# Layer norms taken tile by tile inside an output projection

## The edit

The statistics of x_mix move into the last ten steps of the projection: the first half row of a tile in the steps of the third column block, the second half in those of the last. In the last five steps the post norm of the tile before, and its statistics for the second norm, are put behind each step. The second norm of tile 0 stands in step 17 and writes a buffer of its own, xn_first. ScalarE has one root per tile for the post norm (roots 3, 4, 6, 7, 8), one for tile 0's second norm (5) and one for the other tiles' (9), in place of three; it modulates tile 0 between roots 6 and 7.

```diff
--- before.py
+++ after.py
@@ -67,7 +67,7 @@
 FILLS = [POSITION.count(p) for p in range(RING)]
 
 
-N_STD = 7
+N_STD = 11
 N_MOD = 24
 N_COL = 6
 N_HT = 20
@@ -215,6 +215,7 @@
         otmp, t = at("otmp", [2, 256], t)
         assert t <= f_at
         mT_lo, _ = at("mT_lo", [KC, T], z_at, F32R)
+        xn_first, _ = at("xn_first", [1, D], f_at)
         mT_hi, _ = at("mT_hi", [KC, T], q_at, F32R)
         gate1, _ = at("gate1", [2, D], tmp_at + 3840)
 
@@ -873,7 +874,7 @@
                                          w_hi[:, c, :], w_lo[:, c, :], c == 0, c == KC - 1)
                         last.then_inc(out_full, 1)
 
-                ln_turn(1, xn2, [0])
+                ln_turn(1, xn_first, [0])
 
 
                 pe.wait_ge(hT_ready, layer_at(l, N_HT, 12))
@@ -1230,11 +1231,13 @@
                     act.wait_ge(out_full, layer_at(l, N_OUT, 5 * (g - 13)))
                     slot_hi(g)
 
-                root(3, NT)
-                root(4, 1)
+                for k, t in ((3, 0), (4, 1), (5, 0), (6, 2)):
+                    root(k, t + 1, t)
                 act.wait_ge(mod_ready, layer_at(l, 2, 2))
                 modulate(1, [0])
-                root(5, NT, 1)
+                root(7, 4, 3)
+                root(8, 5, 4)
+                root(9, NT, 1)
 
 
                 for j in range(4):
@@ -1362,7 +1365,7 @@
                 weight_hi(NB - 2, 0)
                 gelu(NB - 1)
                 weight_hi(NB - 1, 1)
-                root(6, NT)
+                root(10, NT)
 
 
         @block.vector
@@ -1384,12 +1387,12 @@
                 def root_wait(k):
                     dve.wait_ge(std_ready, layer_at(l, N_STD, k + 1))
 
-                def statistics(src, tiles=range(NT)):
+                def statistics(src, tiles=range(NT), all_of=None):
 
                     for t in tiles:
                         for h in range(2):
                             nc.vector.bn_stats(stats[:, t, h, :], src[:, t, 512 * h:512 * h + 512])
-                    aggregate(tiles)
+                    aggregate(tiles if all_of is None else all_of)
 
                 def aggregate(tiles=range(NT)):
                     a, e = tiles[0], tiles[-1] + 1
@@ -1636,28 +1639,38 @@
                     k, t = j // 5, j % 5
                     s = 0 if t == 0 else 1
                     cols = slice(256 * k, 256 * k + 256)
+                    if j == 15:
+                        dve.wait_ge(ln1_rows, 16 * (l + 1))
                     dve.wait_ge(out_full, layer_at(l, N_OUT, j + 1))
                     tt(otmp[:, j % 2, :], bank(j % 4, 0, 256), gate1[:, s, cols], ALU.mult)
                     dve.drain()
                     stt(x_mix[:, t, cols], x_mix[:, t, cols], ALPHA, otmp[:, j % 2, :], ALU.mult, ALU.add).then_inc(out_done, 1)
                     if j in (4, 9):
                         slot_lo(13 + (j + 1) // 5)
-                dve.drain()
-                dve.wait_ge(ln1_rows, 16 * (l + 1))
-                statistics(x_mix)
-                inverse_root(3)
-
-                post_norm(x_mix, lnr, [0])
-                dve.drain()
-                statistics(x, [0])
-                post_norm(x_mix, lnr, [1])
-                inverse_root(4, [0])
-                normalise(0, xn2[:, 0, :]).then_inc(xn_ready, 1)
-                post_norm(x_mix, lnr, [2, 3, 4])
+                    if k == 2:
+                        nc.vector.bn_stats(stats[:, t, 0, :], x_mix[:, t, 0:512])
+                    if k == 3:
+                        dve.drain()
+                        nc.vector.bn_stats(stats[:, t, 1, :], x_mix[:, t, 512:1024])
+                        aggregate([t])
+                        if t == 2:
+                            inverse_root(5, [0])
+                            normalise(0, xn_first[:, 0, :]).then_inc(xn_ready, 1)
+                        if t >= 1:
+                            inverse_root((3, 4, 6, 7)[t - 1], [t - 1])
+                            post_norm(x_mix, lnr, [t - 1])
+                            dve.drain()
+                            for h in range(2):
+                                nc.vector.bn_stats(stats[:, t - 1, h, :], x[:, t - 1, 512 * h:512 * h + 512])
+                        if t == 1:
+                            aggregate([0])
+                last = NT - 1
+                inverse_root(8, [last])
+                post_norm(x_mix, lnr, [last])
                 dve.drain()
                 others = range(1, NT)
-                statistics(x, others)
-                inverse_root(5, others)
+                statistics(x, [last], others)
+                inverse_root(9, others)
                 for t in others:
                     normalise(t, xn2[:, t, :]).then_inc(xn_ready, 1)
 
@@ -1893,7 +1906,7 @@
                     for h in range(2):
                         nc.vector.bn_stats(stats[:, t, h, :], x[:, t, 512 * h:512 * h + 512])
                 aggregate()
-                inverse_root(6)
+                inverse_root(10)
                 dve.wait_ge(ln2_rows, 16 * (l + 1))
                 post_norm(x, lnr2, range(NT)).then_inc(layer_done, 1)
                 dve.drain()
```

## The computation

```python
def trunk_layer(x, mod, lp, rope, ctx_kv):
    sh1, sc1, g1, sh2, sc2, g2 = jnp.split(mod, 6, axis=-1)
    h = layer_norm(x) * (1.0 + sc1) + sh1
    mix, own_kv = token_mixer(h, lp, rope, ctx_kv)      # ends in (...) @ lp['w_out']
    x = layer_norm(DEEPNORM_ALPHA * x + g1 * mix, lp['ln_g'][0], lp['ln_b'][0])
    h = layer_norm(x) * (1.0 + sc2) + sh2
    x = layer_norm(DEEPNORM_ALPHA * x + g2 * peer_ffn(h, lp), lp['ln_g'][1], lp['ln_b'][1])
    return x, own_kv

def peer_ffn(h, lp):
    ...
    q = (x @ lp['peer_wq']).reshape(t, PEER_HEADS, 2, PEER_HALF)
    sc = jnp.einsum('thpd,hpnd->thpn', q, lp['peer_subkeys']).astype(jnp.float32)
    sv, si = lax.top_k(sc, PEER_TOPK)
    ...
```

## Where the time went without the edit

| what | value |
|---|---|
| time, median of 3 | 4914.27 us (4909.06 to 4917.3) |
| the profiled execution | 4920.49 us, its span 4918.4 us |
| TensorE matmuls busy | 4086.6 us, 83% of the span |
| VectorE busy | 3532.8 us, 72% |
| ScalarE busy | 1394.9 us, 28% |
| share of the last chain: VectorE, TensorE, GpSimd | 33%, 31%, 12% |
| granted TensorE clock, mean | 0.919 of full speed |

### Its profile

The page is one execution under the profiler, slowest core; times in us unless marked ns, Lnnn a source line. Parts: engine busy times, 40 slices in busy tenths (PEclk is TensorE's granted clock), DMA queues, the critical chain, the costliest instruction groups (busy, mean ns, idle before and its releaser), DMA issues.

```text
span 4918.4 us, 65605 instructions
## 1 busy us (share of the span) xinstructions
PE 4086.6 (83%) x23446; PEld 3535.2 (72%) x23446; DVE 3532.8 (72%) x6319; ACT 1394.9 (28%) x1979; POOL 1831.1 (37%) x1075
## 2 busy tenths in 40 slices
PE   6889899724499999999877989987335999999996
PEld 5856789413389888988767658874235898889885
DVE  2417223699989999999942261246998999999998
ACT  3236111212233332333232351112113333323331
POOL 1100000000078777887622000000001887778774
PEclk9989899858799999999988999988678999999998
DMA  5320121203399999999843101111134999999996
GB/s 209 120 83 4 62 78 69 77 0 111 115 382 404 389 395 368 403 390 395 334 178 133 57 31 54 75 61 69 34 111 152 396 402 386 393 369 404 391 398 254
DMA packets 326708, 1074.51 MB, mean 218 GB/s; under 512 B 25376, under 2 KB 123728, under 8 KB 275856
## 3 DMA queue, kind: packets, MB, share of 16 engines
q0 software_dynamic: 151168, 552.73, 29.0%
q1 hardware_dynamic: 75536, 464.03, 24.0%
q10 hardware_dynamic: 99840, 55.58, 3.8%
HBM read 1012.72 MB, written 59.51 MB: 218 GB/s over the span
## 4 chain that ended last, share of the span: by engine, by line
DVE 33%; PE 31%; POOL 12%; DVEq 9%; issue 8%; DMA 4%; ACT 2%; ACTq 0%; SPq 0%
PE PS L574 10%; POOL got_a L549 6%; POOL got_b L549 6%; DVE acc L1820 6%; PE PS L583 5%; PE PS L584 5%; PE PS L585 5%; DVE ring_lo L1790 4%; DVE ohB L1771 3%; DVEq L1812 3%; DVE spare L1820 2%; DMA ring<-weights 2%; DVEq L1797 2%; PE PS L578 2%; PE PS L746 2%
## 5 line engine op out<-in xcount | busy, mean ns | idle before, releaser
L549 POOL DMA_INDIRECT got_a<-u_rows,sidx x256 | 436.6, 1706 | 1772.8 <-DMA gate_matrix<-stg 1677.6
L1265 ACT CAST ring_hi<-ring 128x2048 fp32r<-128x2048 f32 x256 | 489.6, 1913 | 1259.4 <-DMA ring<-weights 1259.4
L583 PE MATMUL PS<-hT_hi,ring_hi 128*128 128x384 f32 x2048 | 687.2, 336 | 8.9 <-DVE ring_lo L1790 8.9
L585 PE MATMUL PS<-hT_hi,ring_lo 128*128 128x384 f32 x2048 | 687.0, 335 | 0.0
L584 PE MATMUL PS<-hT_lo,ring_hi 128*128 128x384 f32 x2048 | 686.3, 335 | 0.0
L583 PE MATMUL PS<-ring_hi,W_hi 128*128 128x512 f32 x1536 | 609.0, 396 | 63.7 <-DVE W_lo L1806 63.7
L584 PE MATMUL PS<-ring_lo,W_hi 128*128 128x512 f32 x1536 | 606.0, 395 | 0.0
L585 PE MATMUL PS<-ring_hi,W_lo 128*128 128x512 f32 x1536 | 605.7, 394 | 0.0
L1790 DVE TENSOR_TENSOR ring_lo<-ring,ring_hi 128x2048 fp32r<-128x2048 f32 x256 | 585.1, 2286 | 0.0
L549 POOL DMA_INDIRECT got_b<-u_rows,sidx x256 | 448.0, 1750 | 136.7 <-issue 72.5
L549 POOL DMA_INDIRECT got_b<-v_rows,sidx x256 | 418.4, 1634 | 151.5 <-DVE acc L1820 80.9
(11 more groups left out here) (274 smaller groups left out, 8327.7 us busy)
## 6 DMA issues: line engine op xcount, KB each, us to landing
ring<-weights SPq DMA_DIRECT2D x392, 1024.0 KB
G<-gate_matrix SPq DMA_DIRECT2D x128, 384.0 KB
gate_matrix<-stg ACTq DMA_DIRECT2D x10, 4096.0 KB, 15.9
gate_matrix<-stg ACTq DMA_DIRECT2D x2, 3584.0 KB, 17.4
x_wait<-x POOLq DMA_DIRECT2D x2, 2560.0 KB, 22.7
x_mix<-x_wait ACTq DMA_DIRECT2D x2, 2560.0 KB, 9.1
lnr<-lnrows POOLq DMA_DIRECT2D x4, 1024.0 KB, 4.9
got_a<-u_rows,sidx POOLq DMA_INDIRECT x256
```

The costliest lines, as they stand in the source:

```text
L549: pool.indirect_dma_start(out=got[n % GB], out_offset=None, in_=u_rows[:, :] if phase % 2 == 0 else v_rows[:, :], in_offset=bass.IndirectO ...
L583: mm(out, a_hi, b_hi, start=first, stop=False)
L585: return mm(out, a_lo, b_hi, start=False, stop=final)
L1265: nc.scalar.copy(ring_hi[s][:, :], ring[:, s, :]).then_inc(hi_ready, 1)
```

## On the chip

The edit hardly moved the run time (-0.35%).

The changed kernel takes 4895.99 us, the median of 6 runs (4890.65 to 4904.38). The kernel before takes 4914.42 us in its 6 runs. The ratio is 0.9965, with a 95% interval of 0.9955 to 0.9975: 18 us less, between 12 and 22. In a second set of runs (the fifth experiment) the ratio was 0.9965 again (0.9951 to 0.9979).

A forecast was written before the change was run, and what follows sets the result against it. The prediction took the serial chain of norms behind each layer's output projection as the bound: xn 15 us earlier, 12 us per layer left after the query copies, 24 us over two layers, giving 4890.5 us, range 4882 to 4902.

The forecast's parts named there:

- The tail is on the path: Behind each layer's last projection product, a serial chain sets the end; TensorE is busy only 1.97 of 21.00 us.
- xn of tile 0 comes 15 us earlier: Second layer, behind the projection: tile 0's normalised xn is ready at about 3296.3 instead of 3311.3 us.
- The four PSUM banks suffice while VectorE lags: Last four projection columns: VectorE, needing about 7 us a tile, falls behind TensorE but still takes the results in time.
- Part is lost because the copies of the queries stand behind the last root: ScalarE copies tile 0's queries only after its last root, so the 15 us earlier start leaves 12 us per layer.
- After it everything moves along: Behind the query copies, all later work, including TensorE's 56.26 us of queries, shifts earlier by the 12 us per layer.
- The size: Whole kernel: two layers at 12 us each give 24 us less, so 4890.5 us.
- The clock in the long queries does not fall: TensorE's long queries, after the tail, keep about their 0.95 clock and do not stay at the tail's 0.61.
- The rival: Long queries left at clock 0.61 take 81 us instead of 52, kernel near 4948 us; any slower result had chance 0.03.

The follow-up runs named there:

- the fifth experiment: Both kernels run again with no edit, for second traces: before 4912.22 us, changed 4895.34 us, ratio 0.9965 (0.9951 to 0.9979).

## Review

### Why the prediction held, and where it was off

The main cause of the measured gain of 18 us (4914.42 to 4895.99, ratio 0.9965, 0.9955 to 0.9975) is that the chain of tile 0's norms, which ran behind the output projection with TensorE almost idle, now runs under its last products: it ends 1.5 us behind the last product instead of 17, and TensorE's stretch with little work before the queries of tile 0 has 5.60 us instead of 21.00. The stretch from the first projection result to the second tile's chosen experts fell from 226.2 us (mean of six layers in traces of the old order) to 214.0 us (six of the new one), in each of the two layers.

- **The tail is on the path: right.** The forecast was that TensorE's idle tail of 21.00 us holds up everything behind it. With the same instructions, but the norms of the last five steps put behind the last step, the kernel took 4903.6 us and lost 5.9 of the 12.2 us per layer. The overlap of these steps is about half of the gain. The other half goes with the statistics taken earlier still and with tile 0 served ahead of the other tiles' work; these two were not taken apart by runs.
- **xn of tile 0 comes 15 us earlier: right.** Measured from the first result of the projection, it went from 72.7 to 57.2 us, 15.5 us.
- **The four PSUM banks suffice while VectorE lags: right.** TensorE was busy 11.50 of the last 11.50 us of the projection, to 3280.4, and VectorE took their last result at 3292.39.
- **Part is lost because the copies of the queries stand behind the last root: right, with the size off by 1.7 us.** The last root starts 78.9 us after the first result (3303.72 - 3224.80); the copy behind the four starts at 80.4 us, where it started at 94.05 us before (3332.61 - 3238.56). That is 13.7 us, where 12 were forecast. The forecast counted VectorE's work ahead of that root 1.5 us too long (to 3319, which is 80.4 us after the first result of before). The forecast did not speak of where ScalarE stands in this: with tile 0 modulated only after the roots of tiles 3 and 4 the kernel took 4906.7 us, and 8.8 of the 12.2 us were lost, since TensorE then idled 14.60 us before its queries.
- **"After it everything moves along", that is, each later stage starts 12 us earlier: here it missed.** This step left out two things. First, the last root now starts 0.5 us behind the end of the queries, all four copies follow it, and TensorE waits 3.17 us for them and not 1.74. The granted clock then falls to 0.50, and the scores of tile 0 take 3.79 us for 2.06, in five of six layers traced. So of the 13.7 us ahead of them 12.0 us are left behind them (97.3 to 85.3 us after the first result). That this is the 12 us of the forecast is luck: a gain 1.7 us larger than counted met a loss of 1.7 us that nobody counted. Second, VectorE's program grew by 33 instructions, and the loop that picks experts, whose turn is over 256 instructions long, began to pause for 2.2 to 2.5 us between turns, two times a layer. The stretch from the second tile's chosen experts to the loop over the experts grew from 322.6 us to 326.7 us. With 33 empty instructions added to the old kernel the pauses appeared there (2.41, 2.19, 2.30, 2.17 us) and the stretch had 326.0 us; with 223 added to the new one they went, and it had 323.2 us.
- **The size.** The forecast was 24 us, the medians show 18.4 us. In two traces of each kernel the stretch that the change acts on became 12.8 us a layer shorter (226.3 to 213.5), the stretch with the pauses 4.1 us longer (322.6 to 326.7), and the loop over the experts 0.5 us shorter (1079.2 to 1078.7): 25.6 - 8.1 + 1.0 = 18.5 us; the rest of the execution was 1.6 us shorter in these traces. So by the traces the term that the forecast lacked is the 8.1 us of the stretch with the pauses. The times do not confirm it as a cost: the old kernel with the pauses took 4914.15 us beside 4912.73 without (ratio 1.0003, 0.9994 to 1.0012), and the new one without them 4894.2 us, where it has 4896.0 with them. The loop over the experts varies by as much from one execution to the next (1074.6 to 1081.5 us a layer), with waits for gathered rows of 10.4 to 17.3 us in it. Why the pauses do not show in the total stays open.
- **The clock in the long queries does not fall: right.** The rival feared 0.61 where the trace had 0.95. After the change the long queries ran at 0.95 again and took 58.14 us, where they took 57.55 before. The clock fell in the short stages ahead of them, where the forecast did not look: from 0.87 to 0.83 in the queries of tile 0, and to 0.50 in its scores.

On the pauses the Trainium skill, "Advanced Engine Details and Errata", section "ISA Cache", says that an engine other than TensorE holds 32 KB of instructions in two lines of 256 each. By that, a loop of more than 256 instructions can lie on two lines or on three, depending on where it starts, and on three it would have to be fetched anew in each turn. The traces agree as far as they go: a shift of 33 instructions brought the pauses, and a shift of 33 + 223 = 256 had none; the packets of one of the two instruction queues went from 62 to 82 with the pauses, and were 66 with the shift of 256. Other shifts were not tried.

### What to carry to other kernels

A chain of short steps at the end of a tiled product can be moved under the product itself once the loop order lets one tile finish ahead of the others; put the tile that feeds the next stage through the whole chain first, and look at every engine in the chain, since one of them keeping the old order (here ScalarE's roots before the modulation) took back most of the gain. Expect the gain of the stretch in the trace, then look for what the new length of each engine's program does to its long loops: pad the old kernel to the new length before you blame the new order. Differences of a few microseconds between two single traces are no evidence; cut several traces at the same events.

### What the hardware showed that was not expected

- 33 more instructions ahead of a long loop cost VectorE 2.16 to 2.50 us at each of two jumps back per layer, with no wait that the profile names; with 223 more in the changed kernel the pauses were gone. In the total time the 33 instructions did not show: 1.0003 (0.9994 to 1.0012).
- TensorE waited 3.11 to 4.67 us between the queries and the scores of tile 0 in the six layers traced of the changed order. In five of them it then ran the scores at half the clock (3.78 to 3.79 us), in the sixth, after 3.47 us, at the full one (2.06 us). In all ten layers traced of the old order and of the two kernels in which one part was undone the wait was shorter (1.74 to 2.23 us), and the scores took 2.06 us.
